# DeltaNet on eight cores: the inversion rounds' products in opposite 64x64 quarters of the array, and the queries' decay row from one transpose

## The chip, the cores and the metric

The kernel runs on the 8 cores of one Trainium2 chip, each with its own sequences of tiles and no exchange between them in the part told here. The metric is the device time in microseconds of the slowest core, median of three runs.

## What is computed

One hybrid decoder layer on a sequence of 1024 tokens of width 1024: a token mixer (gated DeltaNet beside a dilated window attention), cross-attention into 256 memory tokens, and a SwiGLU network, each with a residual and a LayerNorm. The change is in the DeltaNet, which has 8 heads of width 128 and chunks of 64 tokens. For each head and chunk the reference inverts a unit lower triangular matrix by squaring:

```python
def unit_lower_inverse(n):            # n strictly lower triangular, 64 x 64
    t = jnp.eye(C, dtype=n.dtype) + n
    p = n
    for _ in range(int(math.log2(C)) - 1):
        p = p @ p
        t = t + t @ p
    return t
...
n = -jnp.einsum('bhncd,bhnsd->bhncs', kb, k) * dec_strict
t = unit_lower_inverse(n)
u = jnp.einsum('bhncs,bhnsd->bhncd', t, v * beta[..., None])
w = jnp.einsum('bhncs,bhnsd->bhncd', t, kb * jnp.exp(gam)[..., None])
qk = jnp.einsum('bhncd,bhnsd->bhncs', q, k) * dec_incl
q_dec = q * jnp.exp(gam)[..., None]
```

The p of round r is the 2^r-th power of n. It is strictly lower triangular, and its first 2^r diagonals are zero, so turned on its side its first 2^r columns are zero.

## The kernel before

The DeltaNet part is written out by hand: each engine has its own program (`pe_step`, `act_step`, `dve_step`, `pool_step`), one step per head, and semaphores tie them together. Nothing is planned by a scheduler, so TensorE works in the order in which `pe_step` is written. A step g holds three things side by side. The first is head g's own preparation: norms, decay rows, the matrix n, six inversion rounds. The second is the chain of head g-1 over its 8 pieces of 128 tokens, one product at a time (`pe_link`, kinds r, v and s: L553, L562, L567, with L555 and L566 for the output). The third is the projection of the next head's keys, values and queries, cut into shares (`share()`, lines L232 to L234; in the last head L253 to L255, which begin the attention part).

Two chunks of 64 tokens are handled as one 128x128 block. Of each block's two 64x64 diagonal parts the inverse is found by the rounds, and the part below them by two more products (L909, L919) that already use 64x64 quarters of the array. Before a round's products, `dn_p_full` holds p as a 128x128 matrix with zeros outside the two diagonal parts (cleared once by GpSimd), and `dn_pd` holds p and d (the inverse so far), both turned, for each chunk pair.

A round r has two groups, j = 0 into DA and j = 1 into DB, of four chunk pairs each. A group's products are L880 (round 0, 64 columns: p only), L882 (rounds 1 to 4, 128 columns: p and d) and L885 (round 5, 64 columns: d only). After each group follows one link of the chain; then a share of projection, four transposes of the new p (L895), a link, a share, a link. ScalarE copies the new p from DA and DB (L1070) and, after the transposes, into `dn_p_full` (L1076); VectorE does the other half of that copy (L959) and adds to d (L1176). With 22 links in slots 0 to 21 of 24, every group of the heads after the first has a link behind it, and ahead of every group but the first of round 0 stands a link, too. The first head has no chain beside it.

The queries' decay row is made once a head, after the eight keys' rows (L837): one f32 product with the identity (L839) and two with `own_place`, which picks this core's own query places out of the cumulated decay `gam` (L842), all added up in DB. ScalarE takes its exponential (L1044), and VectorE uses it for the query-key decays (L1137).

An f32 product with 128x128 weights appears in the trace as two passes of the array, each with its own load of weights; a transpose appears as one.

Of the kernel before, what the change touches and what calls it, by code (L numbers as in the profile page):

```python
# [15 lines left out]
P = 128  # L16
# [253 lines left out]
def setup(nc, k, a):  # L270
    with ExitStack() as ctx:
# [25 lines left out]
        k.set_up.V_COPIED = V_COPIED  # L297
        SMALL = 6
        CONSTS = 9 + len(k.xpad) + 3
        DB_BANKS, K_BANKS, V_BANKS = (0, 1), (6, 7), (3, 1)  # L300
# [343 lines left out]
def deltanet(nc, k, a):  # L644
    with ExitStack() as ctx:
# [11 lines left out]

        p_full = sb("dn_p_full", [P, TT, P])

# [7 lines left out]
        rowA = sb("dn_rowA", [P, TT])  # L667
        rowQ = sb("dn_rowQ", [P, 1])
        colB = sb("dn_colB", [P, TT])
        kde = sb("dn_kde", [P, TT])  # L670
# [36 lines left out]
        s.p_full_done = [sem(f"dn_p_full_done{j}") for j in range(2)]  # L707
        s.zeros = sem("dn_zeros")
        s.d_turned = sem("dn_d_turned")
# [15 lines left out]
        s.colb = sem("dn_colb")  # L725
        s.qd_zero = sem("dn_qd_zero")
        proj_read = [sem(f"dn_proj_read{i}") for i in range(2)]
        K, V, Q = 0, 1, 2
# [54 lines left out]
        def early(pe, i0, i1):  # L783

            for m, t, i in EARLY[i0:i1]:
# [6 lines left out]
                if t == EARLY_TILES - 1 and i == 1:  # L792
                    last.then_inc(k.w_used, 1)

        def slot(r, i):

            return 4 * r + i

        def pe_step(pe, g):
# [38 lines left out]
            last.then_inc(s.an_rows, 1)  # L838
            pe.matmul(DB[:, QROW], rowQ[:, 0:1].broadcast_to([P, P]), k.ident[:, :], start=True, stop=False)  # L839
            for c in range(OWN_CHUNKS):  # L840
                t = FIRST_OWN_CHUNK + c
                last = pe.matmul(DB[:, QROW], k.gam[:, g, t:t + 1].broadcast_to([P, P]), k.own_place[:, c, :],  # L842
                                 start=False, stop=c == OWN_CHUNKS - 1)
            last.then_inc(s.aq_rows, 1)
            share()
# [14 lines left out]
            for r in range(6):  # L860
                for j in range(2):
# [14 lines left out]
                    for i in range(4):  # L876
                        c = 4 * j + i
                        out = DD[j][:, i * P:(i + 1) * P]
                        if r == 0:
                            last = pe.matmul(out[:, 0:CHUNK], p_full[:, c, :], pd[:, 0, i, j, :], start=True, stop=True)  # L880
                        elif r < 5:
                            last = pe.matmul(tiles(out, CHUNK), p_full[:, c, :], pd[:, :, i, j, :], start=True,  # L882
                                             stop=True)
                        else:
                            last = pe.matmul(out[:, CHUNK:P], p_full[:, c, :], pd[:, 1, i, j, :], start=True, stop=True)  # L885
                    last.then_inc(s.dd_done, 1)
# [67 lines left out]
        def spread_p(copy, j, blocks=(0, 1)):  # L954


            turned = tiles(DC[BLOCKS[j], 0:HALF])
            for e in blocks:
                last = copy(diag(p_full, e, j), turned[:, :, BLOCKS[e]])  # L959
            if 1 in blocks:  # L960
                last.then_inc(s.p_full_done[j], 1)
# [53 lines left out]
        def act_step(act, g):  # L1015
# [36 lines left out]
            copy_proj(act, h, K, 1)  # L1052
            if g == 0:
                act.wait_ge(s.zeros, 2)
            for j in range(2):

                act.wait_ge(s.n_turned, 2 * g + j + 1)
                n = tiles(DA[:, :])
                act.activation(diag(p_full, 0, j), diag(n, 0, j), ACT.Copy)
                act.activation(diag(p_full, 1, j), diag(n, 1, j), ACT.Copy)  # L1060
                act.activation(no[BLOCKS[1], 4 * j:4 * j + 4, :], n[BLOCKS[1], 4 * j:4 * j + 4, BLOCKS[0]], ACT.Copy).then_inc(s.n_copied, 1)
# [41 lines left out]
        def dve_step(dve, g):  # L1103
# [10 lines left out]
            dve.scalar_tensor_tensor(out=rowA[:, :], in0=st[:, 0:TT], scalar=-0.5, in1=k.gl[:, g, :], op0=ALU.mult, op1=ALU.add)  # L1114
            dve.tensor_scalar(rowQ[:, :], st[:, TT:TT + 1], -0.5, -0.5 * math.log(P), ALU.mult, ALU.add)
            after(dve, k.chain.kd_done, g)
# [45 lines left out]
            for r in range(6):  # L1162
                for j in range(2):
# [10 lines left out]
                    else:  # L1174
                        dve.wait_ge(s.dT_added, 10 * g + 2 * (r - 2) + j + 1)
                    dve.tensor_tensor(half(1, j), tiles(DD[j][:, 0:HALF])[:, :, CHUNK:P], half(1, j),  # L1176
                                      ALU.add).then_inc(s.dT_added, 1)
                if r == 5:
# [40 lines left out]
        @on(nc.tensor)  # L1219
        def _(pe):  # L1220

            pe.sem_inc(s.half_done, 2)
            pieces(pe, 0, 4 * KT, PIECES)
            pe.wait_ge(k.set_up.copied, k.set_up.V_COPIED)
            pe.wait_ge(k.set_up.gam_read, 2)
            for g in range(HEADS):
                pe_step(pe, g)
# [13 lines left out]
        @on(nc.vector)  # L1241
        def _(dve):

            conv(dve, 0, Q)
            conv(dve, 0, V)
            for g in range(HEADS):
                dve_step(dve, g)

        @on(nc.gpsimd)
        def _(pool):  # L1250
            pool.wait_ge(k.set_up.x_split, KT + 1)
            for b in range(2):
                pool.memset(qd[b][:, :, :], 0.0).then_inc(s.qd_zero, 1)
            pool.wait_ge(k.set_up.gam_done, 1)
            for t in (p_full, no):
                pool.memset(t[:, :, :], 0.0).then_inc(s.zeros, 1)
            for g in range(HEADS):
# [1108 lines left out]
```

## Time and profile before

| | us |
|---|---|
| median of 3 runs | 907.25 (906.83 to 907.86) |
| the profiled execution, its own time | 915.45 |
| its span, slowest core (core 6) | 914.4 |
| spans of the eight cores | 907.9 to 914.4 |
| TensorE busy, of the span | 872.2 |
| VectorE, ScalarE, GpSimd busy | 621.6, 506.6, 49.5 |

The page and all rows are of core 6. The DeltaNet heads lie from about 50 to 490 us of the span, some 54 us each. A busy share says how much of the time an engine was at work; matmuls are pipelined, each shown with its latency, so the pace of TensorE is read from the distance between starts, not from durations.

### The profile page before, as it was taken

What the parts mean: (1) busy time and instruction counts of PE and PEld (TensorE: products, weight loads), DVE (VectorE), ACT (ScalarE), POOL (GpSimd) and SP (SyncE); (2) the same over time, 40 slices, a digit from 0 to 9 for tenths busy, and PEclk for the clock granted to TensorE, in tenths of its full rate; (3) what the DMA queues carried; (4) which work ended last, traced back from release to release, by engine and by line L of the source; (5) the groups of instructions that cost most, each with busy time, mean ns of one, the idle gap of its engine ahead of it and who ended that gap; (6) DMA issues with size and microseconds to landing.
All of it is one profiled execution on the core that took longest, in us unless ns stands there. A gap on an engine that the chain in (4) does not pass through costs nothing.

```text
span 914.4 us, 16164 instructions; the slowest of 8 cores (907.9 to 914.4 us)
## 1 busy us (share of the span) xinstructions
PE 872.2 (95%) x5072; PEld 744.5 (81%) x5072; DVE 621.6 (68%) x981; ACT 506.6 (55%) x912; POOL 49.5 (5%) x63
## 2 busy tenths in 40 slices
PE   5999999999999999999799999999999999799996
PEld 4887888888888888888687889886887998588885
DVE  4456675856768576675746656759957954778877
ACT  5254555546455554555534275548775764657564
POOL 1020020201102020020200000000000000000000
PEclk9999999999999999999999999999999889988888
DMA  8410101100010010002112258537769995599990
GB/s 260 148 29 19 48 24 27 44 24 25 24 48 24 24 47 22 27 24 65 53 31 85 92 150 248 176 125 231 230 199 302 331 332 193 161 285 323 325 326 30
DMA packets 34113, 118.47 MB, mean 130 GB/s; under 512 B 4208, under 2 KB 5616, under 8 KB 34032
## 3 DMA queue, kind: packets, MB, share of 16 engines
q1 hardware_dynamic: 33024, 113.78, 39.1%
q0 software_dynamic: 1008, 3.67, 1.4%
q8 instruction: 44, 0.72, 0.3%
q14 instruction: 37, 0.30, 0.1%
HBM read 116.91 MB, written 0.52 MB: 128 GB/s over the span
## 4 chain that ended last, share of the span: by engine, by line
PE 90%; DVE 4%; issue 2%; ACT 2%; DMA 1%; DVEq 0%; ACTq 0%; SPq 0%
PE PP L232 7%; PE PP L234 7%; PE PP L233 7%; PE PP L253 6%; PE PP L255 6%; PE PP L254 6%; PE DA L882 4%; PE DB L882 3%; PE ai_p L234 2%; PE ai_p L232 2%; PE ai_p L233 2%; PE DC L895 2%; PE DA L562 2%; PE SC L253 2%; PE ai_p L253 2%
## 5 line engine op out<-in xcount | busy, mean ns | idle before, releaser
L227 DVE TENSOR_TENSOR wlo<-raw,whi 128x1024 fp32r<-128x1024 f32 x114 | 140.0, 1248 | 54.2 <-ACT whi L222 53.1
L222 ACT ACTIVATE whi<-raw 128x1024 fp32r<-128x1024 f32 x114 | 117.7, 1053 | 21.6 <-DMA raw<-in_weights 17.1
L232 PE MATMUL PP<-xh,whi 128*128 128x512 f32 (+2 forms) x320 | 126.5, 395 | 0.7 <-ACTq L1233 0.7
L234 PE MATMUL PP<-xh,wlo 128*128 128x512 f32 (+2 forms) x320 | 116.5, 364 | 0.0
L233 PE MATMUL PP<-xl,whi 128*128 128x512 f32 (+2 forms) x320 | 116.1, 363 | 0.0
L253 PE MATMUL PP<-whi,xh 128*128 128x512 f32 x166 | 72.0, 434 | 2.6 <-DVE wlo L227 1.4
L234 PEld LDWEIGHTS PP<-xh,wlo 128*128 128x128 f32 x320 | 61.2, 191 | 9.8
L255 PE MATMUL PP<-whi,xl 128*128 128x512 f32 x166 | 68.6, 413 | 0.0
L254 PE MATMUL PP<-wlo,xh 128*128 128x512 f32 x166 | 68.6, 413 | 0.0
L232 PEld LDWEIGHTS PP<-xh,whi 128*128 128x128 f32 x320 | 61.8, 193 | 7.3 <-issue 0.8
L233 PEld LDWEIGHTS PP<-xl,whi 128*128 128x128 f32 x320 | 61.7, 193 | 6.0
L1076 ACT ACTIVATE dn_p_full<-DC 64x256 f32<-64x256 f32 x80 | 30.2, 378 | 39.1 <-PE DC L895 38.5
L227 DVE TENSOR_TENSOR xl<-raw,xh 128x1024 fp32r<-128x1024 f32 x38 | 45.1, 1221 | 6.2 <-ACT xh L222 5.1
L253 PEld LDWEIGHTS PP<-whi,xh 128*128 128x128 f32 x166 | 33.9, 204 | 10.5 <-issue 4.6
L253 PE MATMUL PP<-xh 128*128 128x512 f32 x90 | 40.4, 449 | 2.0 <-DVE xl L227 1.2
L222 ACT ACTIVATE xh<-raw 128x1024 fp32r<-128x1024 f32 x38 | 38.7, 1050 | 5.9 <-PE PP L255 2.8
L1070 ACT ACTIVATE dn_pd<-DA 128x256 f32<-128x256 f32 x40 | 15.3, 384 | 47.6 <-PE DA L880 24.1
L255 PEld LDWEIGHTS PP<-whi,xl 128*128 128x128 f32 x166 | 33.7, 203 | 7.4
L959 DVE COPY dn_p_full<-DC 64x256 f32<-64x256 f32 x80 | 34.1, 427 | 7.8 <-PE DC L895 6.6
L254 PEld LDWEIGHTS PP<-wlo,xh 128*128 128x128 f32 x166 | 34.0, 205 | 6.1 <-issue 0.2
L882 PE MATMUL DA<-dn_pd,dn_p_full 128*128 128x128 f32 x256 | 36.0, 283 | 3.0 <-ACT dn_p_full L1076 2.1
L616 DVE SCALAR_TENSOR_TENSOR K<-K,gtot_e,DA 128x128 f32<-128x128 f32 x42 | 14.6, 348 | 34.5 <-PE DA L567 34.5
(413 smaller groups left out, 2084.5 us busy)
## 6 DMA issues: line engine op xcount, KB each, us to landing
raw<-in_weights SPq DMA_DIRECT2D x153, 512.0 KB, 5.4
pr<-in_weights SPq DMA_DIRECT2D x20, 512.0 KB, 7.1
oa<-in_weights SPq DMA_DIRECT2D x10, 512.0 KB, 7.4
qT<-in_weights SPq DMA_DIRECT2D x10, 512.0 KB, 7.3
ga<-in_weights SPq DMA_DIRECT2D x10, 512.0 KB, 6.7
xn<-in_x_frame SPq DMA_DIRECT2D x8, 512.0 KB, 11.8
turned_p<-in_ln_g POOLq DMA_DIRECT2D x3, 512.0 KB, 6.6
turned_p<-in_ln_b POOLq DMA_DIRECT2D x3, 512.0 KB, 7.8
```

The source lines that it names most:

```text
L222: act.activation(split_part(k, u, 0), tiles(k.raw[raw_slot(u)]), ACT.Copy).then_inc(k.w_rounded, 1)
L227: dve.tensor_tensor(split_part(k, u, 1), tiles(k.raw[raw_slot(u)]), split_part(k, u, 0).bitcast(F32), ALU.subtract).then_inc(k.w_split, 1)
L232: pe.matmul(out, w_hi, x_hi, start=first, stop=False)
L233: pe.matmul(out, w_hi, x_lo, start=False, stop=False)
L234: return pe.matmul(out, w_lo, x_hi, start=False, stop=last)
L253: pe.matmul(out, h, hi[:, c, :], start=first and i == 0, stop=False)
L254: pe.matmul(out, h, lo[:, c, :], start=False, stop=False)
L255: done = pe.matmul(out, l, hi[:, c, :], start=False, stop=last and i == 1)
L562: pe.matmul(bank.v, ch(s.nT[b], c), s.rbuf[:, :] if c else ch(s.vb[b], 0), start=True, stop=True).then_inc(s.v_done, 1)
L882: last = pe.matmul(tiles(out, CHUNK), p_full[:, c, :], pd[:, :, i, j, :], start=True, stop=True)
L959: last = copy(diag(p_full, e, j), turned[:, :, BLOCKS[e]])
L1076: spread_p(lambda out, src: act.activation(out, src, ACT.Copy), 0, blocks=(j,))
```

## The change

Each product of an inversion round is written as two, one for each 64x64 diagonal part: weights, moving side and output of part b2 lie in partitions 0 to 63 or 64 to 127, so the two stand in opposite quarters of the array. `dn_p_full` (128 columns a chunk pair, with zeros) becomes `dn_p_blocks` (64 columns, without), and GpSimd's clearing of it and of `dn_no` goes. From round 1 on, the first 2^r columns of both halves are left out of the product (`zeros(r)`), and in VectorE's additions. The outputs keep their places in DA and DB.

For the decay row, the sum of `gam` over the core's own places, with the constant of the scaling, is made for all heads at once ahead of the first (`dn_own_gam`); each head's `dn_rowQ` adds its column on VectorE, and one transpose takes the place of three products.

```diff
+        def zeros(r):
+            return 2 ** r if r else 0
...
-            pe.matmul(DB[:, QROW], rowQ[:, 0:1].broadcast_to([P, P]), k.ident[:, :], start=True, stop=False)
-            for c in range(OWN_CHUNKS):
-                t = FIRST_OWN_CHUNK + c
-                last = pe.matmul(DB[:, QROW], k.gam[:, g, t:t + 1].broadcast_to([P, P]), k.own_place[:, c, :],
-                                 start=False, stop=c == OWN_CHUNKS - 1)
-            last.then_inc(s.aq_rows, 1)
+            pe.transpose(DB[:, QROW], rowQ[:, 0:1].broadcast_to([P, P]), k.ident[:, :]).then_inc(s.aq_rows, 1)
...
-                        c = 4 * j + i
-                        out = DD[j][:, i * P:(i + 1) * P]
-                        if r == 0:
-                            last = pe.matmul(out[:, 0:CHUNK], p_full[:, c, :], pd[:, 0, i, j, :], start=True, stop=True)
-                        elif r < 5:
-                            last = pe.matmul(tiles(out, CHUNK), p_full[:, c, :], pd[:, :, i, j, :], start=True,
-                                             stop=True)
-                        else:
-                            last = pe.matmul(out[:, CHUNK:P], p_full[:, c, :], pd[:, 1, i, j, :], start=True, stop=True)
+                        for b2 in BLOCKS:
+                            turned_p = p_blocks[b2, 4 * j + i, :]
+                            out = DD[j][b2, i * P:(i + 1) * P]
+                            if r == 0:
+                                last = pe.matmul(out[:, 0:CHUNK], turned_p, pd[b2, 0, i, j, :], start=True, stop=True)
+                            elif r < 5:
+                                last = pe.matmul(tiles(out, CHUNK)[:, :, zeros(r):], turned_p, pd[b2, :, i, j, zeros(r):],
+                                                 start=True, stop=True)
+                            else:
+                                last = pe.matmul(out[:, CHUNK + zeros(r):P], turned_p, pd[b2, 1, i, j, zeros(r):],
+                                                 start=True, stop=True)
...
-                last = copy(diag(p_full, e, j), turned[:, :, BLOCKS[e]])
+                last = copy(p_blocks[BLOCKS[e], 4 * j:4 * j + 4, :], turned[:, :, BLOCKS[e]])
...
-            dve.tensor_scalar(rowQ[:, :], st[:, TT:TT + 1], -0.5, -0.5 * math.log(P), ALU.mult, ALU.add)
+            dve.scalar_tensor_tensor(out=rowQ[:, :], in0=st[:, TT:TT + 1], scalar=-0.5, in1=own_gam[:, g:g + 1], op0=ALU.mult,
+                                     op1=ALU.add)
...
-                    dve.tensor_tensor(half(1, j), tiles(DD[j][:, 0:HALF])[:, :, CHUNK:P], half(1, j),
-                                      ALU.add).then_inc(s.dT_added, 1)
+                    d = half(1, j)[:, :, zeros(r):]
+                    dve.tensor_tensor(d, tiles(DD[j][:, 0:HALF])[:, :, CHUNK + zeros(r):P], d, ALU.add).then_inc(s.dT_added, 1)
...
+            for c in range(OWN_CHUNKS):
+                last = pe.matmul(DC[:, 0:HEADS], k.own_place[:, c, :], k.gam[:, :, FIRST_OWN_CHUNK + c],
+                                 start=c == 0, stop=c == OWN_CHUNKS - 1)
+            last.then_inc(s.own_gam_done, 1)
```

On TensorE, in round 1 of the second head, the program stood so before (K holds the odd heads' buffers of the chain; a row gives output, inputs, and the shape of the moving side, and counts products, not passes):

```order
L562 MATMUL DA<-K,dn_nT 128x128
L882 MATMUL DA<-dn_pd,dn_p_full 128x128 x4
L567 MATMUL DA<-K,dn_kn 128x128
L882 MATMUL DB<-dn_pd,dn_p_full 128x128 x4
L553 MATMUL DA<-K,dn_kbg 128x128
L232 MATMUL PP<-xh,whi 128x512
```

and so it stands after the change:

```order
L563 MATMUL DA<-K,dn_nT 128x128
L886 MATMUL DA<-dn_pd,dn_p_blocks 64x2x62 x8
L568 MATMUL DA<-K,dn_kn 128x128
L886 MATMUL DB<-dn_pd,dn_p_blocks 64x2x62 x8
L554 MATMUL DA<-K,dn_kbg 128x128
L232 MATMUL PP<-xh,whi 128x512
```

Nothing has moved; four products of 128x128 have become eight of 64 partitions each, between full-array links that stay where they were.

On TensorE, at the decay rows of the first head, before the change:

```order
L831 MATMUL DB<-dn_qT,kT 128x128 x2
L837 MATMUL DC<-ident,dn_rowA 128x128 x8
L839 MATMUL DB<-ident,dn_rowQ 128x128
L842 MATMUL DB<-own_place,gam 128x128 x2
L232 MATMUL PP<-xh,whi 128x512
```

and after it:

```order
L839 MATMUL DB<-dn_qT,kT 128x128 x2
L845 MATMUL DC<-ident,dn_rowA 128x128 x8
L847 MATMUL DB<-ident,dn_rowQ 128x128
L232 MATMUL PP<-xh,whi 128x512
```

Two products are gone from each head, and the third is a transpose now. Their stand-in, two products of 8 columns (L1232), comes once, ahead of the first head's share of projection.

## Rows read from the trace of the kernel before

**Rows 1.** The page's first part: busy time, share, instructions of each engine.

```profile
PE 872.2 (95%) x5072; PEld 744.5 (81%) x5072; DVE 621.6 (68%) x981; ACT 506.6 (55%) x912; POOL 49.5 (5%) x63
```

**Rows 2.** TensorE by stretches: stretch, length, busy, granted clock, DMA.

```profile
115.00:170.00 55.00, 54.83 (x391) 1.00 0.10 30
443.00:497.00 54.00, 48.27 (x329) 0.97 0.16 50
```

**Rows 3.** Groups of TensorE by shape: count, busy us, mean ns, idle before.

```profile
L882 PE MATMUL DA<-dn_pd,dn_p_full 128*128 128x128 f32 x256 | 36.0, 283 | 3.0 <-ACT dn_p_full L1076 2.1 <-issue 0.9
...
L880 PE MATMUL DB<-dn_pd,dn_p_full 128*128 128x64 f32 x64 | 8.2, 270 | 0.1
```

**Rows 4.** Time line of TensorE, second head: start us, us, instruction.

```profile
132.21 0.46 PE L562 MATMUL DA<-K,dn_nT 128*128 128x128 f32 x2
132.68 1.13 PE L882 MATMUL DA<-dn_pd,dn_p_full 128*128 128x128 f32 x8
...
133.87 1.06 PE L882 MATMUL DB<-dn_pd,dn_p_full 128*128 128x128 f32 x8
134.76 0.40 PE L553 MATMUL DA<-K,dn_kbg 128*128 128x128 f32 x2
```

**Rows 5.** Time line of TensorE, end of the first head.

```profile
103.14 0.22 PE L919 MATMUL DA<-dn_x,dn_d 64*64 64x64 f32 x1
103.17 0.22 PE L919 MATMUL DB<-dn_x,dn_d 64*64 64x64 f32 x1
103.19 0.22 PE L919 MATMUL DA<-dn_x,dn_d 64*64 64x64 f32 x1
...
103.49 0.22 PE L919 MATMUL DA<-dn_x,dn_d 64*64 64x64 f32 x1
```

**Rows 6.** Groups of TensorE by shape, the attention scores.

```profile
L1756 PE MATMUL SC<-K,qT 128*128 128x384 f32 x16 | 5.8, 486 | 0.0
...
L1756 PE MATMUL SC<-K,qT 128*128 128x512 f32 x8 | 4.1, 592 | 0.0
```

**Rows 7.** Time line of TensorE, end of the last head.

```profile
484.97 0.40 PE L255 MATMUL DC<-whi,xl 128*128 128x512 f32 x1
485.30 0.41 PE L904 MATMUL DA<-ident,dn_pd 64*64 64x64 f32 x4
...
485.86 0.68 PE L909 MATMUL DC<-dn_pd,dn_no 64*64 64x64 f32 x16
486.47 0.49 PE L575 MATMUL DB<-K,dn_x 128*128 128x128 f32 x2
...
487.03 0.39 PE L254 MATMUL DC<-wlo,xh 128*128 128x512 f32 x1
487.26 0.40 PE L255 MATMUL DC<-whi,xl 128*128 128x512 f32 x1
487.59 0.27 PE L919 MATMUL DA<-dn_x,dn_d 64*64 64x64 f32 x1
```

**Rows 8.** Time line of TensorE ahead of round 2, second head.

```profile
137.09 0.46 PE L567 MATMUL DA<-K,dn_kn 128*128 128x128 f32 x2
137.70 1.13 PE L882 MATMUL DA<-dn_pd,dn_p_full 128*128 128x128 f32 x8 [0.15 <-issue]
```

**Rows 9.** Time line of TensorE at the decay rows, first head.

```profile
64.41 1.04 PE L837 MATMUL DC<-ident,dn_rowA 128*128 128x128 f32 x8
65.28 0.39 PE L839 MATMUL DB<-ident,dn_rowQ 128*128 128x128 f32 x2
65.50 0.61 PE L842 MATMUL DB<-own_place,gam 128*128 128x128 f32 x4
65.87 0.48 PE L232 MATMUL PP<-xh,whi 128*128 128x512 f32 x1
```

**Rows 10.** Waits of TensorE, 57 to 492 us: sum, times, longest.

```profile
PE DC L849 <- DVE dn_x L1129: 2.3, 1, 2.3
PE DA L882 <- ACT dn_p_full L1076: 2.1, 4, 0.5
```

More of the change, by code:

```diff
@@ L298, in setup @@
         SMALL = 6
+        k.set_up.small_loaded, k.set_up.SMALL = small_loaded, SMALL
         CONSTS = 9 + len(k.xpad) + 3
@@ L655, in deltanet @@
         x1 = sb("dn_x1", [P, SEQ])
-        p_full = sb("dn_p_full", [P, TT, P])
+        p_blocks = sb("dn_p_blocks", [P, TT, CHUNK])
         pd = sb("dn_pd", [P, 2, 4, 2, CHUNK])
@@ L668, in deltanet @@
         rowQ = sb("dn_rowQ", [P, 1])
+        own_gam = sb("dn_own_gam", [P, HEADS])
         colB = sb("dn_colB", [P, TT])
@@ L707, in deltanet @@
         s.p_full_done = [sem(f"dn_p_full_done{j}") for j in range(2)]
-        s.zeros = sem("dn_zeros")
         s.d_turned = sem("dn_d_turned")
@@ L726, in deltanet @@
         s.qd_zero = sem("dn_qd_zero")
+        s.own_gam_done = sem("dn_own_gam_done")
+        s.own_gam_read = sem("dn_own_gam_read")
         proj_read = [sem(f"dn_proj_read{i}") for i in range(2)]
@@ L1052, in act_step @@
             copy_proj(act, h, K, 1)
-            if g == 0:
-                act.wait_ge(s.zeros, 2)
             for j in range(2):
@@ L1058, in act_step @@
                 n = tiles(DA[:, :])
-                act.activation(diag(p_full, 0, j), diag(n, 0, j), ACT.Copy)
-                act.activation(diag(p_full, 1, j), diag(n, 1, j), ACT.Copy)
+                for e in range(2):
+                    act.activation(p_blocks[BLOCKS[e], 4 * j:4 * j + 4, :], diag(n, e, j), ACT.Copy)
                 act.activation(no[BLOCKS[1], 4 * j:4 * j + 4, :], n[BLOCKS[1], 4 * j:4 * j + 4, BLOCKS[0]], ACT.Copy).then_inc(s.n_copied, 1)
@@ L1225, in _ @@
             pe.wait_ge(k.set_up.gam_read, 2)
+            pe.wait_ge(k.set_up.small_loaded, 16 * k.set_up.SMALL)
+            for c in range(OWN_CHUNKS):
+                last = pe.matmul(DC[:, 0:HEADS], k.own_place[:, c, :], k.gam[:, :, FIRST_OWN_CHUNK + c],
+                                 start=c == 0, stop=c == OWN_CHUNKS - 1)
+            last.then_inc(s.own_gam_done, 1)
             for g in range(HEADS):
@@ L1245, in _ @@
             conv(dve, 0, V)
+            dve.wait_ge(s.own_gam_done, 1)
+            dve.tensor_scalar(own_gam[:, :], DC[:, 0:HEADS], -0.5 * math.log(P), None, ALU.add).then_inc(s.own_gam_read, 1)
+            dve.wait_ge(s.own_gam_read, 1)
             for g in range(HEADS):
@@ L1253, in _ @@
                 pool.memset(qd[b][:, :, :], 0.0).then_inc(s.qd_zero, 1)
-            pool.wait_ge(k.set_up.gam_done, 1)
-            for t in (p_full, no):
-                pool.memset(t[:, :, :], 0.0).then_inc(s.zeros, 1)
             for g in range(HEADS):
```

## The prediction

> **What bounds the kernel now.** I read four views in this order: the engine shares, the busy times by stretch, the time line of TensorE, and the waits. TensorE is busy 95% of the span [rows 1]. By stretches of one head, the DeltaNet part (57 to 497 us of the span) is tighter than that: 54.83 of 55 us in the second head, and still 48.27 of 54 us in the last, at a granted clock of 1.00 and 0.97, so at the upper level [rows 2]. So in heads 2 to 7 TensorE's own order is the path. A microsecond taken out of it, or put into it, moves everything behind by about as much. Later stages are 95% busy on the same engine too, so I carry a gain or a loss of this part to the end one to one.
>
> **What the array quarters save.** A group is four chunks' products of one half j of a round. It runs now as 8 array passes, two for each f32 product. In the time line a group starts at 133.87 and the next instruction at 134.76: 0.89 us, 0.111 us a pass [rows 4]. There are 6 rounds of 2 groups in each of 8 heads, so 12 x 0.89 = 10.7 us a head. How wide the moving side is matters little: 64 passes with 64 columns cost 8.2 us (0.128 each), 256 with 128 columns 36.0 (0.141) [rows 3]. That is because each pass also loads 128 columns of weights.
>
> After the change a group is 16 smaller passes of 64x64 in opposite quarters. The kernel has this very form already, with 64 columns, in the product by d11 (L919): the DA passes start at 103.14, 103.19 and so on to 103.49, seven starts in 0.35 us, and a DB pass between each two [rows 5]. So a pair of opposite quarters takes 0.058 us, half of 0.111; the two quarters do run side by side. For wider moving sides I need a slope. The attention scores' passes last 486 ns with 384 columns and 592 with 512, 0.83 ns a column [rows 6]. With 5 ns over, this gives 0.111 at 128 and 0.058 at 64, both as measured. Then a pair takes 0.058 us in round 0 (64 columns), 0.108 (124), 0.105 (120), 0.098 (112), 0.085 (96) in rounds 1 to 4, and in round 5 (32 columns) something between 0.032 and 0.058; I take 0.058, since the 64 weight columns stay. The sum is 0.512 us; 8 pairs a group and 2 groups a round make 8.2 us a head. **Saved: 2.5 us a head**, 20 us in all. A full head saves most in rounds 0 and 5; in rounds 1 and 2 the zero columns are too few to matter.
>
> **What the quarters cost.** Between the two groups of a round stands one product of the chain of the head before (L553, L562 or L567), and it uses the full array. So each group is entered from the full array and left to it: 12 round trips in each of heads 2 to 8. The last head shows both directions where nobody is waited for. Entry: full passes L254 to L255 follow at 0.23 us (487.03 to 487.26), but from L255 to the first pass in a quarter it is 0.33, twice (484.97 to 485.30, 487.26 to 487.59) [rows 7]: 0.10 us more. Then 16 quarter passes of L909 from 485.86, two of L575 and one of L253 bring us to 487.03: 1.17 us [rows 7]. Without switches they would be 8 x 0.058 + 2 x 0.111 + 0.23 = 0.92. So another 0.25 us; the first pair and the first full pass each expose their weight loads there. One round trip is thus 0.35 us, and 12 are 4.2 us a head, more than the 2.5 saved. The Trainium skill, page "TensorEngine Tiling (Array Packing)", section "Key Properties", says that changing the tiling mode, not merely the tile, drains TensorE. This trace agrees, with the 0.35 us above.
>
> Part of it is hidden where the engine stands still already before a group. L562 to L882 takes 0.47 us (132.21 to 132.68) where two passes need 0.22 [rows 4], and before round 2 L567 to L882 takes 0.61 (137.09 to 137.70) [rows 8]. An entry there costs at most nothing. A head has some five such places; the hidden sum lies between 0.15 us (the one certain place) and 0.6, and I take 0.45. **A full head: 4.2 - 0.45 - 2.5 = +1.25 us; seven heads (2 to 8): +8.8 us.** I count the eighth too, since during its rounds TensorE is also in line; its idle time stands before them.
>
> The first head has no chain beside it. Its groups j=0 and j=1 adjoin, and before rounds 1 to 4 TensorE waits for ScalarE's copies, 2.1 us in 4 waits [rows 10]. Those waits cover the switches. What is left is the shorter product time on the way round: 16 x 0.111 less 16 x the pair time, in rounds 1 to 4 0.8 us together, and in rounds 0 and 5 0.85 each less about 0.3 of switching. **-1.9 us.** It is less than 2.5 because the switches of rounds 0 and 5 are not covered.
>
> **The queries' decay row.** The products L839 and L842 (6 passes, 65.28 to 65.87 and 0.08 more that shows in the next start) become one transpose. A transpose takes (65.28 - 64.41) / 8 = 0.109 us [rows 9]; 6 x 0.111 - 0.109 = 0.56 us. Seven heads give 3.9 us. In the last head I give it nothing, since TensorE next waits 2.3 us for VectorE's dn_x, whose first inputs are the other rows [rows 10]. The new preparation is two f32 products with 8 columns, 4 passes by 0.111: **+0.45 us** once. VectorE's copy of 8 columns lies beside TensorE's projection work. **-3.9 + 0.45 us.**
>
> **Costed at nothing.** ScalarE's and VectorE's copies into dn_p_blocks have the shapes of those into dn_p_full. VectorE's additions get a little narrower; it is not the bound in full heads. GpSimd's clearing of dn_p_full and dn_no goes, once; GpSimd is busy 49.5 us of the whole span [rows 1] and among TensorE's long waits there is none for it [rows 10], so leaving it out gives nothing. If TensorE were no longer in line these engines' times would count: the round trip through ScalarE's copies is late next, as in the first head.
>
> **The sum.** 8.8 - 1.9 - 3.9 + 0.45 = +3.4 us. The profiled execution took 915.45 us (span 914.4, slowest core), 8.2 us above the median of 907.25. It becomes 918.9, and the median **910.6 us**, 0.4% slower. Within 0.2% (1.8 us) is about what a measurement of this kernel can't tell from no change.
>
> **Rivals.**
> 1. *The switches are cheaper than where I measured them, or more of them hide.* The turning point is plain: 84 round trips stand against 26 us of everything else (17.5 + 3.15 hidden + 1.9 + 3.45), so at 0.31 us a round trip the change is neutral. I have 0.35 from one place, with 512-column passes or f32 passes ahead; entries from a 128-column chain product are nowhere in this trace. At 0.20 us it would be 84 x 0.15 = 12.6 us less: **898 us**. For it speaks that queues could load a quarter's weights early; against it that the 0.33 stands twice, to 10 ns.
> 2. *The quarters don't run side by side here.* L919 writes two different tensors of PSUM, DA and DB; the new products of both quarters go to the same bank of DD[j], in other partitions. If they took turns, each head's 8.2 us of pairs would double: +65 us, **976 us**. Against it: L909's passes, in two column quarters of one bank, stand as 16 in 0.68 us with the last one's latency in it [rows 7]. The Trainium skill, page "TensorEngine Tiling (Array Packing)", section "Restrictions and Gotchas", says that row tiles cannot access the same PSUM bank at once. No row of this trace has opposite quarters in one bank; by that rule the time is this rival's.
> 3. *The decay row buys nothing*, because ScalarE takes it only after the exponentials of the other rows, and the TensorE time goes into a wait behind. Then the 3.9 us stay: **914.5 us**. Against it: in the second to seventh head almost no wait is left to take it.
> 4. *No difference*: switches at 0.31 us, 907 us; the near side of my own case.
>
> **Chances.** My case (round trip 0.29 to 0.45 us) 0.52; rival 1 0.34; rival 2 0.06; rival 3 0.08. My case's own range is 905.6 to 919. The 8-in-10 range drops rival 2 and the far end of rival 1: 84 x 0.15 below and 84 x 0.12 above, 898 to 920. Faster by over 0.2% is rival 1's 0.34; within 0.2% is the low end of my case, 0.20; slower is the rest, 0.46.
>
> **What the profile after would show.** Groups of 16 passes: round 0 and 5 starts of a group about 0.5 us long, rounds 1 to 4 0.7 to 0.9; between the last quarter pass and the second full pass of the chain product about 0.36 us instead of 0.17, and about 0.21 from the last full pass to the first quarter pass. Heads 2 to 7 should each be 1.25 - 0.56 = 0.7 us longer than before. If a group of round 1 spans 1.7 us, rival 2 holds. If the first quarter pass follows the chain product at 0.11 us, rival 1 holds. The granted clock should stay at 1.00 in this part; were it lower, all of the above would be off.

## The result, and the profile after

The changed kernel takes 911.43 us (median of 5 runs, 910.79 to 933.3) against 906.83 (906.0 to 907.86) of the kernel before on the same chip: ratio 1.0052, 95% interval 1.0036 to 1.0068. It is slower by 0.5%, some 4.7 us. The run at 933.3 us was in a slow state, with a lower granted clock on some cores, and all ratios here leave such runs out. The profiled execution took 912.91 us, its slowest core is core 5. First the page's part on busy time, and TensorE in the stretch of the second head (stretch, length, busy, granted clock, DMA):

```profile
PE 861.2 (94%) x5804; PEld 712.6 (78%) x5804; DVE 616.5 (68%) x982; ACT 507.4 (56%) x912; POOL 47.2 (5%) x61
...
115.00:170.00 55.00, 54.53 (x477) 1.00 0.11 30
```

TensorE is busy for 11 us less than in [rows 1], but that is no gain to count: only 1 us of it lies in the DeltaNet part (421.3 us busy after, 422.2 before, medians of the cores), and behind that part the two executions had different clocks (see the end). The head is about as tight as in [rows 2], at the same clock. So TensorE's order still is the path, and distances between starts tell.

Next the time line of TensorE in the second head at round 1 (start us, us, instruction), the place of [rows 4]:

```profile
128.79 0.46 PE L563 MATMUL DA<-K,dn_nT 128*128 128x128 f32 x2
129.18 1.06 PE L886 MATMUL DA<-dn_pd,dn_p_blocks 64*64 64x124 f32 x16
130.18 0.49 PE L568 MATMUL DA<-K,dn_kn 128*128 128x128 f32 x2
130.60 1.06 PE L886 MATMUL DB<-dn_pd,dn_p_blocks 64*64 64x124 f32 x16
131.59 0.49 PE L554 MATMUL DA<-K,dn_kbg 128*128 128x128 f32 x2
```

From the start of a group to the next link it is now 1.00 and 0.99 us (129.18 to 130.18, 130.60 to 131.59). Before, it was 0.96 for the first group (132.68 in [rows 4] to the link at 133.64, the row below) and 0.89 for the second.

```profile
133.64 0.39 PE L567 MATMUL DA<-K,dn_kn 128*128 128x128 f32 x2
```

From the link to the group it is 0.42 (130.18 to 130.60), where two full passes need 0.22: the second full pass and the entry are each 0.10 late.

And the waits of TensorE from 57 to 502 us (sum, times, longest), beside [rows 10]:

```profile
PE DA L563 <- issue: 2.3, 6, 0.5
PE DA L886 <- ACT dn_p_blocks L1079: 2.1, 4, 0.5
...
PE DC L852 <- DVE dn_x L1133: 1.3, 1, 1.3
```

The first of these three is new, six times some 0.4 us: I come back to it.

I also measured each stretch over all eight cores. A head is the distance from the last product of L919 (L924 after) to that of the next head; "DeltaNet" runs from the first transpose of the first head to that product of the eighth. The table has medians over the cores of each profiled execution:

| us | head 1 | heads 2 to 7, each | head 8 | DeltaNet |
|---|---|---|---|---|
| before | 48.64 | 54.61 | 56.86 | 433.18 |
| after | 46.11 | 55.52 | 57.63 | 436.88 |
| `rowq_only` | 48.05 | 54.50 | 56.85 | 431.94 |
| `quads_only` | 46.68 | 55.90 | 57.54 | 439.64 |
| `all_columns` | 46.91 | 56.29 | 58.16 | 442.84 |
| `adjacent` | 46.12 | 57.91 | 59.10 | 452.67 |
| `hoist` | 46.03 | 55.62 | 57.03 | 436.77 |
| `spread` | 46.02 | 55.41 | 57.03 | 435.61 |
| `mixed_hoist` | 46.03 | 54.54 | 55.99 | 429.21 |
| `mixed_spread` | 46.03 | 54.28 | 56.00 | 427.75 |
| `rowq_tap_late` | 48.06 | 54.40 | 56.86 | 431.27 |
| `rowq_vector_early` | 48.86 | 56.03 | 60.43 | 444.50 |
| `after_vector_early` | 46.78 | 56.37 | 61.09 | 446.11 |
| `mixed_vector_early` | 46.65 | 54.72 | 60.24 | 435.16 |

The DeltaNet part is 3.7 us longer, and the timed runs say 4.7. This part is the better gauge: the granted clock is 1.00, the upper level, in its first seven heads and 0.94 to 1.00 in the last, and the cores of one execution agree on heads 2 to 7 within 0.1 us a head. Exceptions are `mixed_spread`, where cores 4 and 5 had 0.92 over the part (the medians hide them), and the three `_vector_early` runs (see there). What comes after depends on the granted clock of the last 100 us (see the end).

### The profile page after: what moved, and what is told of

It reads as the page before. It is cut to its first block, busy times and chain, and to the rows that moved or that the text cites. A ratio compares the mean times of both kernels' runs of the same rounds, so it can differ in the third digit from the quotient of the medians.

```text
span 911.9 us, 17628 instructions; the slowest of 8 cores (895.2 to 911.9 us)
## 1 busy us (share of the span) xinstructions
PE 861.2 (94%) x5804; PEld 712.6 (78%) x5804; DVE 616.5 (68%) x982; ACT 507.4 (56%) x912; POOL 47.2 (5%) x61
## 4 chain that ended last, share of the span: by engine, by line
PE 84%; DVE 5%; issue 4%; DMA 3%; ACT 3%; SPq 0%; DVEq 0%; ACTq 0%
PE PP L232 7%; PE PP L234 7%; PE PP L233 7%; PE PP L253 5%; PE PP L255 5%; PE PP L254 5%; PE DA L886 3%; PE DB L886 3%; PE DA L563 2%; PE ai_p L232 2%; PE ai_p L234 2%; PE ai_p L233 2%; PE DA L554 2%; PE DC L900 2%; PE DA L568 2%
## 5 line engine op out<-in xcount | busy, mean ns | idle before, releaser
L234 PE MATMUL PP<-xh,wlo 128*128 128x512 f32 (+2 forms) x320 | 115.7, 362 | 0.0
L234 PEld LDWEIGHTS PP<-xh,wlo 128*128 128x128 f32 x320 | 60.2, 188 | 9.8
L1079 ACT ACTIVATE dn_p_blocks<-DC 64x256 f32<-64x256 f32 x80 | 30.2, 378 | 44.0 <-PE DC L900 43.4
L964 DVE COPY dn_p_blocks<-DC 64x256 f32<-64x256 f32 x80 | 34.1, 427 | 9.0 <-PE DC L900 7.7
L255 PE MATMUL PP<-xh,xl 128*128 128x512 f32 x90 | 37.2, 413 | 0.0
```

Of the source, the lines that this page charges most:

```text
L234: return pe.matmul(out, w_lo, x_hi, start=False, stop=last)
L255: done = pe.matmul(out, l, hi[:, c, :], start=False, stop=last and i == 1)
L964: last = copy(p_blocks[BLOCKS[e], 4 * j:4 * j + 4, :], turned[:, :, BLOCKS[e]])
L1079: spread_p(lambda out, src: act.activation(out, src, ACT.Copy), 0, blocks=(j,))
```

## The experiments

Rows of the runs below are of core 5, except the groups by shape of `all_columns` (core 1) and the waits of `adjacent` (core 6). Rows of before are of core 6. Dots in a diff stand for lines left out.

### Each part of the change alone

`rowq_only`: the decay row from one transpose, full-array rounds. Against the changed kernel:

```diff
-                        for b2 in BLOCKS:
-                            turned_p = p_blocks[b2, 4 * j + i, :]
...
+                        out = DD[j][:, i * P:(i + 1) * P]
...
+                            last = pe.matmul(tiles(out, CHUNK), p_full[:, c, :], pd[:, :, i, j, :], start=True,
+                                             stop=True)
```

> The kernel before with the decay row's part of the change alone (own_gam made once, one transpose a head). My theory: 0.56 us less of TensorE's time in each of seven heads, 0.45 us more once, so 3.5 us less than before: about 903.3 us, ratio 0.996. Rival (the decay row buys nothing, the time goes into a wait behind it): within 1 us of before. Rival (the loss of the whole change comes from the later stages' clock and not from the DeltaNet heads): no forecast by heads; the heads would be 0.56 us shorter here and the end anywhere.

Measured: ratio 0.9982 (0.9961 to 1.0004), the DeltaNet part 1.24 us shorter, not 3.5.

`quads_only`: the quarters, with the three old products for the decay row.

```diff
-            pe.transpose(DB[:, QROW], rowQ[:, 0:1].broadcast_to([P, P]), k.ident[:, :]).then_inc(s.aq_rows, 1)
+            pe.matmul(DB[:, QROW], rowQ[:, 0:1].broadcast_to([P, P]), k.ident[:, :], start=True, stop=False)
...
```

> The changed kernel with the three old products for the decay row put back, so the array quarters and the left-out columns alone. My theory: the quarters cost 12 round trips of 0.35 us a head against 2.5 us saved, and the queued waits ahead of the chain's first link add some 0.6 us a head that I had not foreseen; in sum about 8 us slower than before, ratio 1.009, each of heads 2 to 7 longer by 1.4 to 1.5 us. Rival (decay row buys nothing): 4.5 us slower, as the whole change. Rival (the clock of the later stages): heads no longer than before by less than 0.5 us each.

Measured: ratio 1.0049 (1.0029 to 1.0068), the DeltaNet part 6.46 us longer, heads 2 to 7 each 1.29. That is less than the 8 us and the 1.4 to 1.5 that I expected. So the quarters are the loss and the decay row a small gain. The parts alone add up to 5.2, together they give 3.7. A likely reason, not tested by itself, is that with TensorE later, more of the decay row's gain is kept.

Where does a head differ? I cut heads 2 to 7 at the same instructions (mean over heads and cores, ns):

| stretch | before | `rowq_only` | `quads_only` | after |
|---|---|---|---|---|
| decay rows to the values' transposes | 5734 | 5185 | 5736 | 5174 |
| to n's transposes | 872 | 913 | 872 | 913 |
| to round 0 | 5063 | 5239 | 5163 | 5335 |
| round 0 | 4821 | 5012 | 4991 | 5027 |
| rounds 1 and 2 | 9877 | 9981 | 10759 | 10758 |
| rounds 3 and 4 | 10112 | 10050 | 10461 | 10401 |
| round 5 | 3498 | 3506 | 3284 | 3286 |

The quarters gain in round 5 (0.21 us) and lose everywhere else: 0.10 just ahead of the rounds, 0.17 in round 0, 0.88 in rounds 1 and 2, 0.35 in rounds 3 and 4. The decay row's 0.55 us appear in full in the first line and come back in the next three: 0.04, 0.18, 0.19.

### What the zero columns are worth

`all_columns`: the quarters without leaving out columns.

```diff
-            return 2 ** r if r else 0
+            return 0
```

> The changed kernel with zeros(r) always 0: no column is left out, everything else as it is. Theory (a pass of a quarter streams its columns at 0.83 ns each, two quarters side by side): group spans in rounds 1 to 4 all near 0.82 us, round 5 as round 0 at 0.46. Against the changed kernel's 0.80, 0.775, 0.73, 0.635 and 0.44 that is 0.02, 0.05, 0.09, 0.19 and 0.03 us a group, 0.75 us a head over both groups; some of it meets waits for VectorE, so heads 2 to 7 longer by 0.5 to 0.75 us, the DeltaNet part by 4 to 6 us. Rival (the quarters' pace is set by their loads or by TensorE's queue and not by columns): spans as in the changed kernel, heads the same within 0.1 us.

Measured: ratio 1.0106 (1.0069 to 1.0144); heads 2 to 7 0.77 us longer than after. From the first to the last start a group now spans 0.82 us in all of rounds 1 to 4, where it was 0.80, 0.78, 0.73 and 0.64. In the changed kernel (first two rows) and here (last row) the groups by shape are (count, busy us, mean ns, idle before):

```profile
L886 PE MATMUL DB<-dn_pd,dn_p_blocks 64*64 64x124 f32 x128 | 8.5, 271 | 0.0
L889 PE MATMUL DB<-dn_pd,dn_p_blocks 64*64 64x32 f32 x128 | 5.2, 221 | 0.0
```

```profile
L886 PE MATMUL DB<-dn_pd,dn_p_blocks 64*64 64x128 f32 x512 | 34.8, 275 | 0.0
```

So in quarters the number of moving columns counts down to about 64. On the full array it doesn't: in before the passes of a group start 0.111 us apart with 64 columns as with 128. That the load of 128 columns of weights hides the narrower moving side there is a likely reason, but no run tested it.

### Fewer switches

`adjacent`: both groups of a round stand together, the two links behind them, so 6 round trips a head instead of 12.

```diff
-                    pe_link(k, pe, chain_bank, g - 1, slot(r, j))
+                pe_link(k, pe, chain_bank, g - 1, slot(r, 0))
                 share()
+                pe_link(k, pe, chain_bank, g - 1, slot(r, 1))
```

> The changed kernel with the two groups of a round side by side in heads 2 to 8, the chain's first link of a round behind both, its second behind the share (ScalarE's and VectorE's parts follow the same order). Half the mode switches go: 6 round trips a head. Theory (a switch costs what the trace shows whatever stands around it): 6 x 0.35 = 2.1 us a head less switching; against it the third link now follows the second with only the four transposes between, which costs a wait of some 0.3 us in five rounds, 1.5 us a head. Heads 2 to 7 shorter by 0 to 1 us, best guess 0.6. Rival (the chain's round trip through ScalarE and VectorE is the real bound of a head, and the switches lie beside it): heads longer by over 1 us.

Measured: ratio 1.0238 (1.0201 to 1.0276), heads 2 to 7 2.4 us longer than after. The waits of TensorE, 120 to 500 us:

```profile
PE DA L554 <- DVE K L617: 9.8, 21, 1.1
PE DA L563 <- DVE K L609: 3.3, 14, 0.3
```

My 0.6 us of gain was wrong. The groups between the links are the cover of the chain's round trips through VectorE and ScalarE; with the links closer together TensorE waits for the copy of the link before, 35 times. The time line of round 1 in the second head shows both places:

```profile
131.20 0.40 PE L234 MATMUL PP<-xh,wlo 128*128 128x512 f32 x1
131.96 0.46 PE L554 MATMUL DA<-K,dn_kbg 128*128 128x128 f32 x2 [0.36 <-DVE K L617]
132.26 0.60 PE L901 MATMUL DC<-ident,dn_pd 128*128 128x128 f32 x4
133.04 0.46 PE L563 MATMUL DA<-K,dn_nT 128*128 128x128 f32 x2 [0.18 <-DVE K L609]
```

From L234 to L554 it is 0.76 us where 0.24 would do, and from the transposes to L563 0.78 where 0.43 would do: 0.87 us in such a round, over 4 us in five. The switches did get fewer, for both links and both groups of this round take 0.33 us less than in the changed kernel (2.47 from 128.18 to 130.65, against 2.80 before), some 2 us a head. The places of the switches are therefore given by the chain, as far as this order shows it.

`mixed_hoist` and `mixed_spread` (below) take the other way: quarters only where they save. In rounds 1 to 4 of heads 2 to 8 the products are full again, but without the zero columns, so `dn_p_full` and its clearing come back. Each has the waits placed as in the run that it is named after.

```diff
+                        if g and 0 < r < 5:
+                            last = pe.matmul(tiles(DD[j][:, i * P:(i + 1) * P], CHUNK)[:, :, zeros(r):], p_full[:, 4 * j + i, :],
+                                             pd[:, :, i, j, zeros(r):], start=True, stop=True)
+                            continue
```

### The new wait ahead of the chain's first link

Ahead of L563 in round 0 of heads 3 to 8 stand nine waits on semaphores. In the trace each takes TensorE's sequencer 0.106 us (starts 0.106 apart, 0.051 long), some 0.95 together. The group in front of it took 0.84 us up to the link before. Now it would take 0.61 (0.46 between its first and last start, 0.15 to the next full pass), so the sequencer is late. TensorE in the third head before, and then after:

```profile
182.32 1.00 PE L880 MATMUL DA<-dn_pd,dn_p_full 128*128 128x64 f32 x8
183.16 0.44 PE L562 MATMUL DA<-K 128*128 128x128 f32 x2
183.44 1.00 PE L880 MATMUL DB<-dn_pd,dn_p_full 128*128 128x64 f32 x8
```

```profile
179.56 0.68 PE L884 MATMUL DA<-dn_pd,dn_p_blocks 64*64 64x64 f32 x16
180.58 0.46 PE L563 MATMUL DA<-K 128*128 128x128 f32 x2 [0.34 <-issue]
181.13 0.68 PE L884 MATMUL DB<-dn_pd,dn_p_blocks 64*64 64x64 f32 x16
```

From the start of the group to the link it is 1.02 us, more than the 0.84 of the full products. At this place the wait takes back what the quarters of round 0 save. The prediction had no such term.

`hoist` moves the nine waits ahead of round 0's share, and drops five repeated ones before the second group.

```diff
+            if g:
+                link_waits(k, pe, g - 1)
...
-                    if r == 0:
+                    if r == 0 and j == 1:
+                        pass
+                    elif r == 0:
```

> The changed kernel, with the semaphore waits of the chain's first link issued ahead of the share that precedes the rounds, and the five waits of round 0, which the second group repeats, issued once. No product moves. Theory (TensorE's sequencer takes about 0.106 us for each wait, and the shorter group of round 0 no longer hides nine of them): 0.45 us less in heads 3 to 8 and 0.16 us less in heads 2 to 8, 3.8 us in all: about 907.6 us, ratio 1.001 to before. Rival (the queue empties for another reason, such as fetching the greater number of instructions): the gap before L563 in round 0 stays, and the time stays within 1 us of the changed kernel's.

> Quarters only where they pay: in all rounds of the first head, and in rounds 0 and 5 of the others; rounds 1 to 4 of heads 2 to 8 use full 128x128 products again (zero columns left out of them too, p_full with its zeros back). Decay row by one transpose, waits issued early as in the run before. Theory (a round trip costs 0.35 us, a pair of quarters 0.055 to 0.11): each group of round 0 gains 0.084 us, of round 5 0.11, 0.39 a head in seven heads; first head 1.9; decay row 3.45: 8.1 us less than before, 898.7 us, ratio 0.991. Rival (the price is not in the switches but in the number of passes or the stages behind): no more than the decay row's 3.5 us gained, 903 us or above.

Measured: `hoist` 1.0037 (1.0009 to 1.0065), heads unchanged at 55.62 where I expected 0.6 us less; `mixed_hoist` 0.9951 (0.9928 to 0.9974), about half of the gain that I expected. In `hoist` round 0 became 0.45 us shorter, but the stretch before it 0.54 longer: in their new place the waits stand behind n's transposes, 0.11 us each, and are no better covered.

```profile
172.92 1.20 PE L860 MATMUL DA<-ident,dn_nT 128*128 128x128 f32 x8
174.46 0.47 PE L232 MATMUL PP<-xh,whi 128*128 128x512 f32 x1 [0.34 <-issue]
```

`spread` puts the waits two at a time between the share's long products.

```diff
+                for n in range(cuts[i], cuts[i + 1]):
+                    do(pe, n, n + 1)
+                    for sem, v in waits[:2] if i == 3 else ():
+                        pe.wait_ge(sem, v)
```

> The changed kernel with the nine waits of the chain's first link put two at a time behind the 512-column products of the share before the rounds' inputs are turned, where the queue ahead of TensorE is not drained by short passes, and round 0's repeated five waits issued once. In the run before the same waits stood behind short transposes and moved the idle time there (0.54 us more before the rounds, 0.45 less in round 0). Theory (the sequencer takes 0.106 us a wait and leads TensorE by only some 0.4 us): round 0 shorter by 0.45 us in heads 3 to 7 and nothing added elsewhere, so heads 2 to 7 at 55.1 against 55.5, the DeltaNet part 2.5 to 3 us shorter than the changed kernel's. Rival (VectorE sets the time at which round 0's results are needed): the 0.45 us come back as waits of TensorE in rounds 0 and 1, heads within 0.1 us of the changed kernel's.

> Quarters in all rounds of the first head and in rounds 0 and 5 of the others, full products in their rounds 1 to 4, one transpose for the decay row, waits spread as in the run before this. Theory: the 0.54 us that the early waits cost ahead of the rounds come back: heads 2 to 7 at 54.0 us, the DeltaNet part at 426 us, 7 us below the kernel before; whole time about 900 us, ratio 0.992 to 0.993. Rival (VectorE paces the head at 54.5 us): heads stay at 54.4 to 54.6, the part at 429.

Measured: `spread` 1.0038 (1.0017 to 1.006), heads 55.41; `mixed_spread` 0.9956 (0.9936 to 0.9975), lowest run 902.38 us. `mixed_spread` is faster than both kernels. Its heads 2 to 7 take 54.28 us, where I expected 54.0. Against `spread`, from which it differs in the products of rounds 1 to 4 and their operand, that is 1.13 us less: so much do the quarters cost in these four rounds. In `spread` the issue time is gone, and only 0.11 us a head are won, not 0.4. So moving the waits is worth 0.1 us a head, as long as VectorE is as close behind as it is here. TensorE and VectorE in the third head of `spread`:

```profile
180.58 0.60 PE L908 MATMUL DC<-ident,dn_pd 128*128 128x128 f32 x4
181.32 0.46 PE L555 MATMUL DA<-K 128*128 128x128 f32 x2
```

```profile
176.90 4.07 DVE L1011 SCALAR_TENSOR_TENSOR kT<-xpad,cw,kT 128x1024 f32<-128x1024 f32 x3
180.89 0.28 DVE L612 COPY K<-DA 128x128 f32<-128x128 f32 x1
```

L555 waits for VectorE's copy of K, which stands behind three instructions of the keys' convolution: 0.74 us from the transposes to L555 where 0.43 would do. VectorE is right behind. In the changed kernel's third head it works from 171.85 us at the latest (the view begins there) to 182.68 without a gap, from the decay rows (L1133) to the end of the convolution (L1003):

```profile
171.85 1.11 DVE L1133 SCALAR_TENSOR_TENSOR dn_x<-DC,dn_colB,neg_strict 128x128 f32<-128x128 f32 x4
...
178.60 4.08 DVE L1003 SCALAR_TENSOR_TENSOR kT<-xpad,cw,kT 128x1024 f32<-128x1024 f32 x3
```

### Is it VectorE that takes the decay row's gain?

`rowq_tap_late`: `rowq_only`, and the last convolution instruction moved behind the copy of the new p in round 0.

```diff
-            conv(dve, h, K)
+            conv(dve, h, K, taps=range(CONV - 1))
...
                         spread_p(dve.tensor_copy, 1)
+                        if r == 0:
+                            conv(dve, h, K, taps=(CONV - 1,))
```

> The decay row from one transpose and full-array rounds; VectorE's last of the four tap instructions of the keys' convolution (1.36 us) is moved from ahead of round 0's chain copies to behind VectorE's copy of the new p in round 0, where it stood idle for 1.47 us. Theory VectorE: from the decay rows on VectorE works 10 us without a gap, and the chain's copy of K waits behind the convolution, which costs TensorE 0.18 us of each of heads 2 to 7; moving the tap frees it, while the 0.21 us at the transposes of n stay. Heads 2 to 7: 54.50 less 0.18 = 54.3 us; the DeltaNet part 431.9 less 1.1 = 430.8. Rival: the 0.18 us belong to something else (the copies of ScalarE, or the order of TensorE's own waits): heads stay at 54.5. Either way the time is within 0.3% of the kernel before, so the profile decides.

Measured: ratio 0.9982 (0.997 to 0.9993). VectorE and TensorE in the third head, first of `rowq_only`, then of this kernel:

```profile
178.35 4.07 DVE L997 SCALAR_TENSOR_TENSOR kT<-xpad,cw,kT 128x1024 f32<-128x1024 f32 x3
182.34 0.28 DVE L614 COPY K<-DA 128x128 f32<-128x128 f32 x1
...
182.15 0.60 PE L894 MATMUL DC<-ident,dn_pd 128*128 128x128 f32 x4
182.78 0.46 PE L554 MATMUL DA<-K 128*128 128x128 f32 x2
```

```profile
178.19 2.69 DVE L997 SCALAR_TENSOR_TENSOR kT<-xpad,cw,kT 128x1024 f32<-128x1024 f32 x2
181.57 0.29 DVE L614 COPY K<-DA 128x128 f32<-128x128 f32 x1 [0.69 <-PE DA L568]
...
182.00 0.60 PE L894 MATMUL DC<-ident,dn_pd 128*128 128x128 f32 x4
182.44 0.39 PE L554 MATMUL DA<-K 128*128 128x128 f32 x2
```

The wait of 0.18 us at L554 is gone, as the theory said. Round 0 is 0.24 us shorter, round 1 0.14 longer, so the head gains 0.10, half of what I expected. Of the 0.45 us that a head keeps from the decay row's gain, this run ties 0.10 to VectorE's convolution.

`rowq_vector_early`, `after_vector_early` and `mixed_vector_early` add a second move: VectorE's two additions for the query-key decays, and ScalarE's exponential of them, stand later. Of it ScalarE's part:

```diff
-            act.wait_ge(s.x2_ready, g + 1)
-            act.activation(x2[b][:, :, :], x2[b][:, :, :], ACT.Exp).then_inc(s.x2_exp, 1)
             copy_proj(act, h, K, 1)
+            act.wait_ge(s.x2_ready, g + 1)
+            act.activation(x2[b][:, :, :], x2[b][:, :, :], ACT.Exp).then_inc(s.x2_exp, 1)
```

> As the kernel with the late tap, and in addition VectorE's two additions for the query-key decays (0.5 us) and ScalarE's exponential of them stand behind what makes n, p and the values ready, so n comes 0.3 us earlier. Theory VectorE: the second part of the wait (0.21 us a head, at the transposes of n) goes too: heads 2 to 7 at 54.1 us, which is 0.5 less than the kernel before and so nearly the whole 0.56 us of the three products; the DeltaNet part 433.2 less 3.5 less 0.6 of the first head = 429.5; about 904 us, ratio 0.996. Rival: the decay products were never on the path for more than the 0.11 us that was found; heads stay at 54.3 to 54.5 and the ratio at 0.998.

> The changed kernel with both of VectorE's moves (late tap, late additions for the query-key decays). Theory: in the changed kernel only the wait at the transposes of n is left of the two (the transposes of the new p no longer wait, since the switches of round 0 made TensorE later), so heads 2 to 7 go from 55.52 to 55.3 us and the DeltaNet part from 436.9 to 435.6: some 910 us, still slower than the kernel before, by 0.3%. Rival: VectorE's order has nothing to do with it, 55.5 and 911.4.

> Quarters only in the first head and in rounds 0 and 5, full products without the zero columns elsewhere, the link's waits spread, and now both of VectorE's moves. There the transposes of the new p waited for VectorE for 0.30 us a head and those of n for 0.18. Theory VectorE: both go, heads 2 to 7 from 54.3 to 53.8 us, the DeltaNet part from 427.8 to 425, some 901 us, ratio 0.993. Rival: 54.3 and 903.6 stay.

Measured: 1.0151 (1.0134 to 1.0168), 1.0145 (1.0131 to 1.0159) and 1.0019 (1.0006 to 1.0031): a clear miss, by a mistake of mine. The transposes of n did lose their wait (from the start of the pass before them to the pass behind them, 938 ns instead of 1117 in `rowq_vector_early`). But ScalarE's program is in order too: its exponential now waited for VectorE's late additions, and behind it stood ScalarE's copies of n, for which round 0 waits. The waits of TensorE and the time line of ScalarE in `rowq_vector_early`:

```profile
PE DA L879 <- ACT dn_no L1060: 8.0, 7, 3.5
```

```profile
178.74 0.42 ACT L1051 ACTIVATE dn_x<-dn_x 128x256 f32<-128x256 f32 x1 [3.04 <-DVE dn_x L1150]
179.06 0.36 ACT L1058 ACTIVATE dn_p_full<-DA 64x256 f32<-64x256 f32 x1
```

The granted clock over the DeltaNet part was also lower in these three runs than in the others, 0.98 to 0.99 on most cores against 0.996, so a part of their length isn't this wait. They confirm the wait at n's transposes and say nothing on what the head would take without it. That stays open.

## Why the prediction came out as it did

The forecast of 910.6 us is 0.8 us from the 911.43 measured. Its +3.4 us holds 0.45 for the preparation ahead of the DeltaNet part; for that part alone it is +3.0, against +3.7. That the total is so close is in part luck. The decay row saved 1.1 us less than forecast, and against that head 8 lost 0.6 less and the preparation's 0.45 didn't show. The direction isn't luck: the quarters lose because of the switches.

- **TensorE's order is the path: right**, for heads 2 to 7 [rows 2]. What I did not see is how close VectorE stands behind it.
- **Pair pitches: right.** The first to last starts of a group, 7.5 pitches, are 0.80 us in round 1, 0.78, 0.73, 0.64 in rounds 2 to 4, 0.46 and 0.44 in rounds 0 and 5: 0.107, 0.103, 0.097, 0.085, 0.062, 0.058 us a pair, against 0.108, 0.105, 0.098, 0.085, 0.058, 0.058. (In round 0 the pairs behind the first stand 0.058 apart.)
- **The round trip of 0.35 us: right.** The first quarter pass comes 0.205 us after the last full one, the full pass 0.195 (round 1) or 0.149 (round 0) after the last quarter pass, the second full one another 0.213. In round 1 this is 0.205 + 0.80 + 0.195 + 0.213 = 1.41 us where 0.111 + 8 x 0.108 + 0.111 = 1.09 would do: 0.33; in round 0 in the same way 0.34. From the last quarter pass to the second full one it is 0.36 us in round 0, as forecast, and 0.41 in round 1. Entries from a 128-column chain product cost what the one from a projection product did [rows 7]. The Trainium skill, page "TensorEngine Tiling (Array Packing)", section "Key Properties", has it that a change of mode drains TensorE; the trace agrees, as the first quarter pass comes at 0.205 us where a full one would at 0.111.
- **A full head +1.25 us: right as a sum in heads 2 to 7** (`quads_only` +1.29), but two of its parts are off and offset each other. For rounds 1 to 4 its terms give 8 x 0.35 - 0.45 - 0.78 = +1.57 us; measured is +1.23. There I took 0.89 us for every full group, from one of them. In five of the eight groups of these rounds it is 0.96 (as 132.68 to 133.64), so the quarters save 0.36 more. For rounds 0 and 5 the terms give -0.3; measured is +0.06 with the stretch ahead of round 0. Round 5 alone is at -0.21. In round 0 TensorE's sequencer comes late with the waits on both sides of the chain's first link, and VectorE is close behind.
- **Head 8: the same +1.25 was wrong**, it is +0.7 (56.86 to 57.54). Even before, TensorE waits there for VectorE and ScalarE for some 8 us in all, so it is not the path throughout. That the switches hide in these waits is likely but not shown.
- **The first head -1.9 us: right** (48.64 to 46.68 in `quads_only`).
- **The decay row -0.56 us a head: wrong in heads 2 to 7.** It holds only in the first head (-0.59). Alone it is worth 0.11 in heads 2 to 7; beside the quarters 0.38 (55.90 to 55.52). So -3.9 us was -1.24 alone and -2.8 beside them. It is what rival 3 says, which I gave 0.08: the time goes into waits behind, though behind VectorE, and not ScalarE alone. I argued that there was almost no wait to take it; but a view of waits shows those that exist, not those a third of a microsecond away. VectorE works without a gap from the decay rows to the copy of K. For 0.10 us of the head `rowq_tap_late` shows it; for the rest it is argued from the waits.
- **The preparation +0.45 us**: not seen; the first transpose starts at 53.2 us before and 53.1 after, over cores that scatter by 3 us, so 0.45 us could hide in it.
- **Rival 2, quarters taking turns in one bank: refuted.** The group of 16 passes in DA spans 0.80 us, not 1.7. The Trainium skill, page "TensorEngine Tiling (Array Packing)", section "Restrictions and Gotchas", says that row tiles can't access one bank of PSUM at once; for opposite quarters, which differ in rows and columns, the measurement decides otherwise. The 0.20 us a round trip of **rival 1** and the 0.31 of **rival 4** are not what the traces show (0.33 to 0.34).
- **The clock: right.** It stayed at 1.00 in this part, with 0.97 in the last head as in [rows 2].

## What to carry to other kernels

Count the switches between full array and quarters, not only the array passes: at about 0.33 us a round trip, a group of 8 full passes gains by quarters only well under 96 columns. By the figures above, quarters take 8 x 0.085 + 0.33 = 1.01 us with 96 columns and 0.80 with 64, where the full group took 0.89 with 128 and 0.84 with 64. Before taking an instruction off a tight engine, look how long the next engine has worked without a gap up to the place where they meet: its slack can bound the gain, and not the instruction's time. And a wait costs its sequencer time even when it is already met; put waits behind long instructions, and when a shared in-order engine's step is moved, read what stands behind it.

## What the runs showed of the hardware

- A semaphore wait that is already met takes TensorE's sequencer 0.106 us; nine of them in front of a product stick out behind a group of 0.61 us and not behind one of 0.84.
- Opposite 64x64 quarters write one bank of PSUM side by side: a pair of passes with 64 columns in 0.058 us, with 124 columns in 0.107.
- A round trip from the full array to quarters and back costs 0.33 us over the passes themselves.
- In the last 100 us of the span cores differ in their granted clock within one execution. These are TensorE's rows of the changed kernel for core 5 and then core 6 (stretch, length, busy, granted clock, DMA, GB/s):

```profile
800.00:895.00 95.00, 95.00 (x374) 0.82 0.91 294
```

```profile
800.00:895.00 95.00, 86.66 (x384) 0.98 0.86 286
```

Core 5 ends at 911.9 us and core 6 at 895.5. The profiled execution of before stands at 0.81 (core 6) here, and it also had 0.94 in the 100 us from 500 us on where the changed kernel had 1.00; from the end of the DeltaNet part to the last instruction its cores took 423 to 428 us, the changed kernel's 406 to 421. What decides it was not tried. A comparison of single profiled executions by their spans is off by as much as this, 15 us, three times the effect studied.
